# Chunk decay by a backward scan and an RMS inverse root on GpSimd, in a gated-recurrence decoder layer

### Which function is being tuned?

```
f = lb + (1 - lb) * sigmoid(z_f);  k = 1 - f;  v = z_i;  q = silu(z_q)
b  = cumsum(log f) within the chunk
qd = q * exp(b);   kd = k * exp(-b);   kt = k * exp(b[last] - b)
att = tril(qd kd^T);   o_intra = att v;   chunk_kv = kt^T v
S <- exp(b[last]) * S + chunk_kv;   o = o_intra + qd S_start
o = o * rsqrt(mean(o^2) + eps) * w * silu(z_og)          # per head
```

### What does the change do?

The per-token decay to the chunk's end is no longer the reciprocal of P times P at the chunk's end. A scan that runs backward over the tokens (all access patterns reversed) multiplies up the forget gates from the chunk's end: R. KT is the gate factor Fk times R; KD is KT times the reciprocal of P at the chunk's last token only. Both products are on VectorE; before, KT's was on GpSimd. The scan takes a mask with ones at the chunk ends and reads the gates one token ahead, so the gate tile gets a pad of 16 columns. R lies in the buffer of Fa, and the attention output O32 moves from the gates' buffer to that of P (for the samples to R). The inverse root of the RMS norm is one power of -0.5 on GpSimd instead of a bit-trick start and three Newton steps on VectorE; three `yield`s of the stream go away with it.

```diff
-            S_.rP = carve(wd, F32); S_.trP = T(nm + "rP")
+            S_.rPx = carve(wd + 16, F32); S_.trP = T(nm + "rP")
+            S_.rP = S_.rPx[:, :wd]
+            S_.R = S_.Fa; S_.tR = S_.tFa
+            S_.RL = carve(16, F32); S_.tRL = T(nm + "RL")
...
-            S_.O32 = S_.rP; S_.tO32 = S_.trP
+            S_.O32 = S_.P; S_.tO32 = S_.tP
...
+        SS.O32, SS.tO32 = SS.R, SS.tR
...
+        def SUFFIX(out, d0, d1, r=(), w=()):
+            K.op("dve", lambda e: e.tensor_tensor_scan(out=out[:, ::-1], data0=d0[:, ::-1], data1=d1[:, ::-1], initial=1.0, op0=ALU.mult, op1=ALU.add), r, w)
...
+        MSET(EM_P, 0.0, w=[tEM])
+        MSET(EM_S, 0.0, w=[tEM])
+        MSET(EM_P.rearrange("p (a b) -> p a b", a=8)[:, :, 63:64], 1.0, w=[tEM])
+        MSET(EM_S.rearrange("p (a b) -> p a b", a=16)[:, :, 7:8], 1.0, w=[tEM])
...
+                MSET(S_.rPx[:, S_.wd:], 0.0, w=[S_.trP], eng="pool")
...
-                RCP(B.rP[:, :n], B.P[:, :n], r=[B.tP], w=[B.trP]); yield
-                TT(B.KD[:, :n], B.Fk[:, :n], B.rP[:, :n], ALU.mult, r=[B.tFk, B.trP], w=[B.tKD])
                 c3 = lambda a_: a_.rearrange("p (a b) -> p a b", a=nch)
-                TT(c3(B.KT[:, :n]), c3(B.KD[:, :n]), c3(B.P[:, :n])[:, :, L - 1:L].to_broadcast([128, nch, L]), ALU.mult, r=[B.tKD, B.tP], w=[B.tKT], eng="pool")
+                RCP(B.RL[:, :nch].unsqueeze(2), c3(B.P[:, :n])[:, :, L - 1:L], r=[B.tP], w=[B.tRL])
+                SUFFIX(B.R[:, :n], B.rPx[:, 1:n + 1], EM_S if is_s else EM_P[:, :n], r=[B.trP, tEM], w=[B.tR]); yield
+                TT(B.KT[:, :n], B.Fk[:, :n], B.R[:, :n], ALU.mult, r=[B.tFk, B.tR], w=[B.tKT])
+                TT(c3(B.KD[:, :n]), c3(B.KT[:, :n]), B.RL[:, :nch].unsqueeze(2).to_broadcast([128, nch, L]), ALU.mult, r=[B.tKT, B.tRL], w=[B.tKD])
                 TT(B.QD[:, :n], B.Qs[:, :n], B.P[:, :n], ALU.mult, r=[B.tQs, B.tP], w=[B.tQD])
...
-                TS(ys_.bitcast(I32), xs_.bitcast(I32), 1, None, ALU.arith_shift_right, r=[B.tRSs], w=[B.tRSs])
-                TS(ys_.bitcast(I32), ys_.bitcast(I32), -1, 0x5f3759df, ALU.mult, ALU.add, r=[B.tRSs], w=[B.tRSs])
-                TS(hs_, xs_, -0.5, None, ALU.mult, r=[B.tRSs], w=[B.tRSs]); yield
-                for _ in range(3):
-                    TT(ts_, ys_, ys_, ALU.mult, r=[B.tRSs], w=[B.tRSs])
-                    TT(ts_, ts_, hs_, ALU.mult, r=[B.tRSs], w=[B.tRSs])
-                    STT(ys_, ts_, 1.5, ys_, ALU.add, ALU.mult, r=[B.tRSs], w=[B.tRSs]); yield
+                TT(ys_, xs_, NHALF[:, 0:ntile], ALU.pow, r=[B.tRSs, tCB], w=[B.tRSs], eng="pool"); yield
```

More of the change, by code:

```diff
@@ L253, in mk_set @@
             S_ = HSet()
+            S_.wd = wd
             S_.Fa = carve(wd, F32); S_.tFa = T(nm + "Fa")
@@ L271, in mk_set @@
             S_.D1 = carve(wd, F32); S_.tD1 = T(nm + "D1")
-            S_.toks = [S_.tFa, S_.tFk, S_.tP, S_.trP, S_.tQs, S_.tKD, S_.tKT, S_.tQD, S_.tVT, S_.tSG, S_.tAM, S_.tKTT, S_.tRSs, S_.tD1]
+            S_.toks = [S_.tFa, S_.tFk, S_.tP, S_.trP, S_.tQs, S_.tKD, S_.tKT, S_.tQD, S_.tVT, S_.tSG, S_.tAM, S_.tKTT, S_.tRSs, S_.tD1, S_.tR, S_.tRL]
             return S_
@@ L313, in build_nc @@
         NHALF = carve(8, F32); ZERO = carve(64, F32); DUMMY = carve(8, F32); tDUM = T("DUM")
-        ONES32 = carve(128, F32)
+        EM_P = carve(512, F32); EM_S = carve(128, F32); tEM = T("EM")
         CTF = v3(carve(8 * 17, F32), 8); tCTF = T("CTF")
@@ L450, in build_nc @@
         MSET(ONESB, 1.0, w=[tCB])
-        MSET(ONES32, 1.0, w=[tCB])
         CPY(SEQMB, CONS[:, 384:400], r=[tCONS], w=[tCB])
```

### What did one profiled run look like?

One profiled execution on the slowest core, in us unless ns is written; L12 is line 12 of the kernel. 1 busy time (PEld: TensorE's weight loads), 2 busy tenths in 40 slices (PEclk: granted clock), 3 DMA queues, 4 the chain that ended last, 5 costly groups with the idle time before them and its releaser, 6 DMA issues.

```text
span 2650.5 us, 30702 instructions; the slowest of 8 cores (2613.4 to 2650.5 us)
## 1 busy us (share of the span) xinstructions
PE 1397.1 (53%) x9240; PEld 801.1 (30%) x9240; DVE 1039.1 (39%) x2327; ACT 708.0 (27%) x1276; POOL 178.6 (7%) x165
## 2 busy tenths in 40 slices
PE   1354443377379724444448649763334332581993
PEld 0232222144145412222225326432122221240551
DVE  1344543312422154445442442234555562225225
ACT  3333334333344222333221121012232221112101
POOL 0000100011000000001101000000111110010000
PEclk9676665688689866666669969886566555796996
DMA  7322023556268712000001403313211313331331
GB/s 228 131 96 69 28 80 137 169 178 213 97 201 284 246 45 75 32 33 32 1 32 64 143 17 111 95 33 111 68 60 64 96 33 40 68 124 40 112 104 40
DMA packets 102544, 253.70 MB, mean 96 GB/s; under 512 B 24176, under 2 KB 46960, under 8 KB 92144
## 3 DMA queue, kind: packets, MB, share of 16 engines
q1 hardware_dynamic: 102384, 251.75, 29.8%
HBM read 197.20 MB, written 54.52 MB: 95 GB/s over the span
## 4 chain that ended last, share of the span: by engine, by line
PE 41%; DVE 20%; issue 14%; DMA 13%; ACT 8%; POOL 2%; DVEq 1%; SPq 1%; ACTq 0%; POOLq 0%
PE PS L369 41%; DVE arena L357 11%; ACT arena L364 7%; DVE arena L360 4%; DMA arena<-wada 3%; DMA arena<-xT 2%; DVE arena L354 2%; DMA arena<-win 2%; DMA arena<-wd 2%; POOL arena L357 2%; DMA arena<-wscr 1%; DMA zps<-arena 1%; ACT arena L366 1%; DVEq L150 1%; DVE arena L352 1%
## 5 line engine op out<-in xcount | busy, mean ns | idle before, releaser
L369 PE MATMUL PS<-arena 128*128 128x512 bf16 (+5 forms) x9104 | 1379.4, 311 | 1225.7 <-ACT arena L364 423.8
L369 PEld LDWEIGHTS PS<-arena 128*128 128x128 bf16 x9104 | 789.4, 105 | 1814.1 <-issue 1437.5
L364 ACT ACTIVATE arena<-PS 128x512 f32<-128x512 f32 (+8 forms) x588 | 266.2, 471 | 1151.9 <-PE PS L369 815.8
L364 ACT ACTIVATE arena<-arena 128x128 bf16<-128x128 f32 (+8 forms) x527 | 355.7, 701 | 610.3 <-DVE arena L360 170.6
L357 DVE TENSOR_TENSOR arena<-arena 128x4 f32<-128x4 f32 (+15 forms) x713 | 340.7, 487 | 71.7 <-ACT arena L364 25.3
L357 POOL TENSOR_TENSOR arena<-arena 128x512 bf16<-128x512 f32 (+6 forms) x152 | 175.0, 1154 | 1447.3 <-DVE arena L357 961.0
L357 DVE TENSOR_TENSOR arena<-arena,PS 128x512 bf16<-128x512 f32 (+2 forms) x212 | 117.8, 555 | 311.6 <-PE PS L369 221.0
L360 DVE SCALAR_TENSOR_TENSOR arena<-arena,PS 128x128 f32<-128x128 f32 (+2 forms) x352 | 129.3, 396 | 272.2 <-ACT arena L364 203.9
L375 DVE TENSOR_TENSOR_SCAN arena<-arena 128x512 f32<-128x512 f32 (+2 forms) x48 | 41.2, 901 | 307.3 <-ACT arena L364 307.3
L360 DVE SCALAR_TENSOR_TENSOR arena<-PS,arena 128x512 f32<-128x512 f32 x92 | 57.9, 630 | 193.0 <-PE PS L369 165.1
L366 ACT ACTIVATE arena<-arena 128x512 f32<-128x512 f32 (+4 forms) x136 | 89.8, 696 | 119.6 <-DVE arena L354 118.2
(11 more groups left out here) (9 smaller groups left out, 37.9 us busy)
## 6 DMA issues: line engine op xcount, KB each, us to landing
arena<-wscr SPq DMA_DIRECT2D x112, 512.0 KB, 5.0
wscr<-arena SPq DMA_DIRECT2D x56, 512.0 KB, 9.1
arena<-win SPq DMA_DIRECT2D x26, 1024.0 KB, 7.9
arena<-wada SPq DMA_DIRECT2D x24, 1024.0 KB, 6.7
arena<-xT SPq DMA_DIRECT2D x32, 384.0 KB, 5.8
arena<-wg SPq DMA_DIRECT2D x11, 1024.0 KB, 8.5
arena<-wu SPq DMA_DIRECT2D x11, 1024.0 KB, 8.5
arena<-wd SPq DMA_DIRECT2D x16, 704.0 KB, 6.7
```

The costliest lines, as they stand in the source:

```text
L364: K.op("act", lambda e: e.activation(out=out, in_=in_, func=func, scale=scale), r, w)
L369: K.op("pe", lambda e: e.matmul(out, lhsT=lhsT, rhs=rhs, start=start, stop=stop), r, w)
```

### How long did it take before?

| | |
|---|---|
| time, median of 3 runs | 2654.92 us (2644.93 to 2658.43) |
| span of the profiled execution (its slowest core) | 2650.5 us; the record gives no separate time for it |
| spans of the eight cores | 2613.4 to 2650.5 us |
| TensorE matmul busy | 1397.1 us (53%) |
| VectorE busy | 1039.1 us (39%) |
| ScalarE busy | 708.0 us (27%) |
| GpSimd busy | 178.6 us (7%) |
| mean granted TensorE clock, slowest core | 0.735 |
| chain that ended last | PE 41%; DVE 20%; issue 14%; DMA 13%; ACT 8%; POOL 2% |

### What was expected?

The prediction took the recurrence stage's serial chain of short dependent steps, with TensorE idle, as the bound. Scan 36, power 80 less 10 hidden, and samples 20 sum to 126 us: 2530 us, between 2475 and 2590.

### Faster or slower?

Run time went down by 5.3%.

The changed kernel takes 2513.36 us (median of 4 runs, 2505.60 to 2516.74); the kernel before takes 2654.92 us beside it. The ratio is 0.9468, 95% interval 0.9439 to 0.9497: 5.3% faster, about 141 us. The forecast was 2530 us with a range of 2475 to 2590.

The account below looks back on a forecast made before the run.

Parts of the forecast that it names:

- The main cause: Recurrence stage: TensorE idles through a chain of short dependent steps between two lockstep heads' projections; shortening it saves 126 us.
- The scan part: Recurrence scans: backward scan replaces the large reciprocal, saving about 2.5 us per 512-token pair, 0.8 per 256-token pair, 36 us.
- the price of a product: Scan stretch: one more product per stream moves from GpSimd to VectorE, costing about 0.8 us at 512 tokens.
- The wait for GpSimd's product: Scan stretch: the second stream no longer waits for its 1.25 us GpSimd product.
- The power part: RMS norm: GpSimd powers, estimated 0.4 us each, replace 5.3 us of Newton steps; 4 us saved per pair, 80 us in all.
- The sample streams: Last pass: eight sample streams save about 2.5 us each, 20 us together.
- What the first pass hides: First pass: 10 us taken off where a pair's end is hidden behind the weight loads.
- The way to a slower kernel: RMS norm: a GpSimd power of about 5 us on tiny tiles costs 200 us, giving about 2695 us; slower 0.04.
- a backward scan at the reciprocal's rate: Recurrence scans: a backward scan as slow as the reciprocal would only cancel the 36 us.

### Why was the prediction right?

The prediction said that in the recurrence stage TensorE waits on a chain of short dependent steps of two heads in lockstep, that the change shortens this chain in two places, and that the kernel gets faster by 126 us, to 2530. It was 141 us, 2513.

**The main cause held, and was shown.** The time fell because the dependent chain between a pair's projections got shorter, by 8.2 us for a pair of 512 tokens (13.44 to 10.14 us around the scans, 9.63 to 4.68 around the RMS root). It did not fall because VectorE had less to do: with the Newton steps run once more where VectorE idles, VectorE had 53 us more work and the kernel took 2512.14 us, the same as without them (ratio 0.938 to 0.955 of the kernel before; by VectorE's work it should have been 0.967). And with each GpSimd power done twice, VectorE's work unchanged, a head pair of the second pass grew by 3.4 us on core 1, the length of the extra powers, and by 2.9 over all cores. That VectorE's saved 135 us lie near the gain is no sign of the contrary: most of its removed work was on the chain. Nor is TensorE's higher granted clock the cause (a mean of 0.735 on the slowest core before, 0.746 after): in a head pair of the second pass its matmuls are busy for 40.6 us before and 40.3 after on average over the cores, where the head pair gained 14.1.

**The scan part was under-sized**: forecast 36 us, on the chain 12 x 3.3 + 8 x 1.28 = 50 us, and 61 with the backward scan alone, sample streams included. The backward scan at the forward one's price was right (1177 against 1212 ns). What was missed is the price of a product: 0.8 us was the mean of four, of which one was held up by GpSimd's product and took 1.55 us, the others 0.63 to 0.68. With GpSimd's product moved to VectorE nothing holds them, and six take 4.06 us where four took 3.29, so the move cost 0.77 us and not 1.6. The wait for GpSimd's product, which the forecast counted as saved, was not on this stretch: from the last of the products to the second masked product it is 1.44 us before and after. The forecast's own terms come to 2.3 us for a large pair without that saving and to 3.5 with it; it wrote 2.5, and 3.3 was measured.

**The power part was under-sized too, with two errors in it**: 4 us a pair were forecast, 4.95 measured (4.98 at 256 tokens: 8.21 to 3.23 us). The power costs 1.0 us on four columns, not the 0.4 that was estimated from no row. But the two streams' powers do not both stand in the chain: the first runs while the second stream's sum is still being made, the second while VectorE works on the first's result, so 0.41 us stay where 1.3 were forecast. The two errors went opposite ways, which was luck; and the second power is hidden by only 0.24 us, so that any longer power would be paid for.

**The sample streams were over-sized.** Eight at 2.5 us, 20 us, were forecast, from no row. A head pair of the last pass gained 10.3 us over the eight cores, of which its prompt pair has 8.2, so about 2 for two sample streams, 8 us in all.

**What the first pass hides was right where it was named, and missed elsewhere.** The forecast took off 10 us where a head pair's end lies behind the first pass's weight loads. Over the eight cores a head pair gained 14.1 us in the second pass and 10.9 in the first, 3.2 us less at each of three boundaries, about 10. In the first pass ScalarE must cast the next head pair's weights before it can go on; the chain there now holds a weight load of 9.59 us, and TensorE waits. With half of these loads left out the first two head pairs fell from 78 to 74 us, the level of the second pass, so it is the loads. For the boundary to the fourth head pair this wasn't shown. Another 7 us are missing behind it: on average over the cores the stretch from the first pass's fourth head pair to the second pass gained 7.4 us, and the same stretch from the second pass to the third 14.4. No run takes this apart.

The terms as measured: 50 + 99 (20 x 4.95) + 8 - 17 = 140 us, against the 141 of the ratio. The scan and the power were too small by 14 and 19 us, the samples too large by 12 and what is hidden too small by 7. These errors partly cancelled, so that the forecast came nearer than its terms were; the mechanism was right, the closeness in part luck.

The way to a slower kernel that the prediction named, a power of 5 us, didn't come: the longest form takes 1.0 us. Of a backward scan at the reciprocal's rate it said that this would only cancel the 36 us of the scan part; by its own rows that would have cost 12 x 4.2 + 8 x 2.1 = 67 us, and so a loss of some 30.

### What carries over to other kernels?

Where two streams run in lockstep between matmuls, price a change by the chain (from the last input to the next matmul, on the timeline), not by the engine's busy time; a tiny instruction costs its place in the chain, 0.27 us from start to start here, and the same instruction after the chain cost nothing that could be measured. Before adding up savings over repeats, look at each kind of repeat: a shorter chain meets the next wait, here the weight loads of the first pass, and what is saved beyond that is given back. Take the price of an instruction from a row where the engine has the neighbours that it will have after the change, and look at the instructions one by one: a mean can hide a single one that was held up.

### What did the runs show of the hardware?

A scan over reversed access patterns runs at the forward scan's rate (1177 and 1212 ns on 128x512), while a reciprocal of the same tile took 3311. A GpSimd power of two tiny tiles takes 1008 ns for 4 columns, 696 for 2 and 557 for 1: some 150 ns for each column above 400, an estimate from these three rows.

VectorE is held up by GpSimd. The group of bf16 products of two float32 tiles, 128x512, takes 830 ns on average before; with the backward scan alone added, where KT's product is no longer on GpSimd, 684; with the GpSimd power alone added, where it still is, 829. The first line is of the kernel with the power alone, the second of that with the scan alone (groups by form).

```profile
L357 DVE TENSOR_TENSOR arena<-arena 128x512 bf16<-128x512 f32 x72 | 56.8, 829 | 2.9 <-DVE arena L357 0.6
```

```profile
L362 DVE TENSOR_TENSOR arena<-arena 128x512 bf16<-128x512 f32 x72 | 48.3, 684 | 2.5
```

One by one, the slow mean is a few long products among free ones. Of the four products of a pair before, three take 0.63 to 0.68 us and one 1.55: it starts while GpSimd's product runs (194.08 to 195.32 us) and ends 0.55 us after it. All 13 products of over 1.3 us in that core's trace began inside a GpSimd instruction and ended 0.55 us after it.

```profile
194.08 1.24 POOL L357 TENSOR_TENSOR arena<-arena 128x512 bf16<-128x512 bf16 x1 [27.66 <-DVE arena L357]
194.32 1.55 DVE L357 TENSOR_TENSOR arena<-arena 128x512 bf16<-128x512 f32 x1
```

The same happens to a cast of four numbers. After the change it takes 0.17 us for the first stream, beside a GpSimd power, and 1.01 us for the second, at 200.62 us: that one starts inside GpSimd's product (200.34 to 201.61) and ends 0.02 us after it, as do all 12 such casts in that core's trace. Before the change it was the same, 1.00 us at 218.51 us, so some 0.8 us of this wait are still in the chain of each large pair.

The Trainium skill (SBUF — State Buffer, section "Who interferes with whom") says that a VectorE instruction with two inputs in SBUF contends with a GpSimd instruction that reads SBUF, and that casts can contend too. It says that in VectorE's modes with two ports whichever was issued first has the shared port pair for the whole instruction, and the other is blocked. The long products and casts agree: each began inside a GpSimd instruction and ended only after it. The short cast beside a power was not held; why isn't shown.
